# Delta rule stage: sums of squares taken in the convolution stage, triangular inputs built in the norm stage, outputs gated before they are normed

## The chip, the cores and the metric

One core of one Trainium2 chip runs the whole kernel as one program. The metric is the device time of one execution in microseconds (us), the median over runs. TensorE does the matrix products, VectorE and ScalarE the elementwise work (ScalarE also the functions such as silu, exp and ln), GpSimd further elementwise work, and SyncE issues most of the DMAs.

## The reference

The reference is one inference step of a two-layer decoder on 512 prompt tokens and 8 x 8 sample tokens. The change touches the gated delta rule of the second layer, which has 8 heads of width 128. Cut to what matters:

```python
def l2norm(x):
    xf = x.astype(jnp.float32)
    return xf * lax.rsqrt(jnp.sum(xf * xf, axis=-1, keepdims=True) + 1e-6)

qkv, z, b_raw, a_raw, dil = split_cols(h @ lp['w_in'], ...)
qkv, new_conv = causal_conv(qkv, conv_buf, lp['gdn_conv_w'], None)
qkv = jax.nn.silu(qkv).reshape(bsz, t, 3, GDN_HEADS, GDN_HEAD_DIM)
q = l2norm(qkv[:, :, 0]) * (GDN_HEAD_DIM ** -0.5)
k = l2norm(qkv[:, :, 1])
v = qkv[:, :, 2]
o, new_gdn = gated_delta(q, k, v, g, beta, s0, chunk)
o = rmsnorm(o, lp['gdn_norm_w']) * jax.nn.silu(z)
```

`gated_delta` builds, for each head and chunk, triangular matrices from the cumulative sum of g and from beta, inverts one, and carries a 128x128 state from chunk to chunk.

## The kernel before

All tiles hold one head's channel on each of the 128 partitions and the tokens along the free axis: 512 prompt tokens and 64 sample tokens, 576 in all. The eight heads go in two groups of four, p = 0 and 1. For each group four kinds of stage follow each other. A stage is a block in which every engine has its own instruction list, and all engines meet at its end.

1. `project_conv` projects and convolves 12 units (q, k and v of four heads). One unit is 48 matmuls of 288 columns into two PSUM banks, which `proj_matmuls` (L411) issues. ScalarE evacuates the unit with four copies (L791 to L794), VectorE forms the four convolution taps (L806 to L828), and ScalarE takes silu of the unit before (L778). The banks rotate over four units. In every second pass ScalarE also casts the next 1 MB chunk of weights (L259), and GpSimd subtracts to get the low half of it (L271). The layer before uses the same function for its own convolution.
2. `gdn_l2norm`, through `norm_over_partitions`, norms q and k, which are eight tiles. ScalarE squares four tiles (L2831). TensorE sums each over the partitions with a matrix of ones, in two matmuls of 512 and 64 columns (L2824, L2825). ScalarE takes the logarithm of all four (L2833, L2834). The same follows for the other four, and then four exponentials of two tiles each (L2838). VectorE multiplies each tile by its factor (L2854). At the start TensorE also turns the convolution state, VectorE copies it out (L2845), and SyncE stores it.
3. `gdn_pair` runs twice, on two heads each time. TensorE first spreads the rows of two inputs over the partitions (L3067, L3068): `UG`, the mask times g, and `IB`, the identity times beta. For the first pair GpSimd builds `UG` (L2945) and VectorE builds `IB` (L3013) at the start of the stage, and TensorE waits for them; for the second pair GpSimd builds both at the end of the first (L2961, L2962).
4. `gdn_norm`, also through `norm_over_partitions`, norms and gates four output tiles. VectorE multiplies each tile by its factor (L2865), and then by the weight and the gate (L2868).

The order of the work within an engine is the order in which its list is written. A semaphore that an instruction waits for holds up all that stands behind it in that list.

Of the kernel before, what the change touches and what calls it, by code (L numbers as in the profile page):

```python
# [15 lines left out]
F32 = mybir.dt.float32  # L16
# [726 lines left out]
def project_conv(nc, K, name, first, n_ch, HW, bias, SX, keep, work):  # L743
# [9 lines left out]
    last_chunk = first + n_ch // 2 - 1  # L753
    with stage(nc, f"{name}_raw", f"{name}_kept", f"{name}_tap", f"{name}_conv",
               f"{name}_silu", f"{name}_zero") as (block, raw_ready, kept, tap, conv_done, silu_done, zeroed):
# [11 lines left out]
        @block.tensor  # L767
        def _(pe):
            for u in range(n_ch):
                if u % 2 == 0:  # L770
                    W = split_wait(K, pe, first + u // 2)
                if u >= 4:
                    pe.wait_ge(raw_ready, 4 * (u - 3))
                proj_matmuls(K, pe, W, "T", u % 2, u % 4).then_inc(K.mm, 1)
# [5 lines left out]
        @block.scalar  # L780
        def _(act):
            for u in range(n_ch):
                if u % 2 == 0:
                    split_high(K, act, first + u // 2 + 1)
                act.wait_ge(K.mm, before + u + 1)
                if u >= 2:
                    act.wait_ge(conv_done, u - 1)
                    act.wait_ge(kept, u - 1)
                s = XC[:, u % 2, PW:].rearrange("p (b s) -> p b s", b=NB)
                b = 2 * (u % 4)  # L790
                act.copy(XC[:, u % 2, CONVK - 1:CONVK - 1 + HALF], K.PS[:, b, 0:HALF]).then_inc(raw_ready, 1)  # L791
                act.copy(XC[:, u % 2, CONVK - 1 + HALF:PW], K.PS[:, b + 1, 0:SEQ - HALF]).then_inc(raw_ready, 1)
                act.copy(s[:, :, CONVK - 1:], K.PS[:, b + 1, SEQ - HALF:HALF].rearrange("p (b s) -> p b s", b=NB)).then_inc(raw_ready, 1)
                act.copy(s[:, :, 0:CONVK - 1], HW[:, u, 0:NHIST].rearrange("p (b s) -> p b s", b=NB)).then_inc(raw_ready, 1)  # L794
                if u >= 1:
                    silu(act, u - 1)
            silu(act, n_ch - 1)
# [1875 lines left out]
def gdn(nc, K):  # L2673

    with ExitStack() as ctx:
# [11 lines left out]
        for p in range(2):  # L2687
            with ExitStack() as c2:
                SX = c2.enter_context(nc.sbuf_tensor(f"g_SX{p}", [P, 3 * HH, TP], F32))
                cols = gdn_cols(p)  # L2690
                with ExitStack() as c3:
                    keep = c3.enter_context(nc.sbuf_tensor(f"g_keep{p}", [P, 12, 27], F32))
                    project_conv(nc, K, f"gconv{p}", K.at["gconv"] + 6 * p, 12, HW[:, p], False, SX, keep, high)
                    gdn_l2norm(nc, K, SX, high, 2 * HH, HH, (keep, rows, cols))
                with ExitStack() as c3:
                    big = c3.enter_context(nc.sbuf_tensor(f"k_big{p}", [P, 8, TP], F32))
                    S = c3.enter_context(nc.sbuf_tensor(f"k_S{p}", [P, HH, P], F32))
                    for q in range(HH // 2):
                        gdn_pair(nc, K, C, SX, (high[:, 0:8 * TP].rearrange("p (s n) -> p s n", s=8), big[:]), S, q, HH * p)
                gdn_norm(nc, K, C, SX, high, HH, HH * p)  # L2700
# [95 lines left out]
def norm_over_partitions(nc, K, tiles, high, scale, apply, conv=None):  # L2796


    N = len(tiles)
    RS = high[:, 0:N * TOK].rearrange("p (s n) -> p s n", s=N)  # L2800
    with stage(nc, "squared", "summed", "logged", "rs_ready", "used", "kept_turned", "kept_out") as (
            block, squared, summed, logged, rs_ready, used, kept_turned, kept_out):
        if conv:
            keep, rows, cols = conv

            @block.sync
            def _(sp):
                sp.wait_ge(kept_out, 3)
                store_conv_state(K, sp, rows, K.o_gdn_conv_p[0], K.o_gdn_conv_s[0], cols)
        else:  # L2810
            @block.sync
            def _(sp):
                sp.wait_ge(K.state_out, 16 * K.n_state_out)

        @block.tensor
        def _(pe):
            if conv:
                turn_kept(K, pe, keep, 12).then_inc(kept_turned, 1)
            for i in range(N):
                pe.wait_ge(squared, i + 1)  # L2820
                if i == 4:
                    pe.wait_ge(logged, 2)
                c = i % 4
                pe.matmul(K.PS[:, c, :], K.ones[:], RS[:, i, 0:SEQ], start=True, stop=True)  # L2824
                pe.matmul(K.PS[:, 4, c * TS:(c + 1) * TS], K.ones[:], RS[:, i, SEQ:TOK], start=True, stop=True).then_inc(summed, 1)  # L2825

        @block.scalar
        def _(act):
            for b in range(0, N, 4):
                for i in range(b, b + 4):  # L2830
                    act.activation(RS[:, i, :], tiles[i], ACT.Square).then_inc(squared, 1)  # L2831
                act.wait_ge(summed, b + 4)
                act.activation(RS[:, b:b + 4, 0:SEQ], K.PS[:, 0:4, :], ACT.Ln, scale=scale, bias=K.eps[:]).then_inc(logged, 1)  # L2833
                act.activation(RS[:, b:b + 4, SEQ:TOK], K.PS[:, 4, 0:4 * TS].rearrange("p (s n) -> p s n", s=4), ACT.Ln,  # L2834
                               scale=scale, bias=K.eps[:]).then_inc(logged, 1)
            for i in range(0, N, 2):
                act.wait_ge(logged, 2 * (i // 4 + 1))
                act.activation(RS[:, i:i + 2, :], RS[:, i:i + 2, :], ACT.Exp, scale=-0.5).then_inc(rs_ready, 1)  # L2838

        @block.vector  # L2840
        def _(dve):
            if conv:
                dve.wait_ge(kept_turned, 1)
                for i in range(3):
                    dve.tensor_copy(rows[0:27, 512 * i:512 * (i + 1)], K.PS[0:27, 5 + i, :]).then_inc(kept_out, 1)  # L2845
            for i in range(N):
                dve.wait_ge(rs_ready, i // 2 + 1)
                apply(dve, i, RS[:, i, :]).then_inc(used, 1)


def gdn_l2norm(nc, K, SX, high, n, n_q, conv):

    tiles = [SX[:, i, 0:TOK] for i in range(n)]
    norm_over_partitions(nc, K, tiles, high, 1.0, lambda dve, i, rs: dve.scalar_tensor_tensor(  # L2854
        tiles[i], tiles[i], P ** -0.5 if i < n_q else 1.0, rs, ALU.mult, ALU.mult), conv)


def gdn_norm(nc, K, C, SX, high, n, h0):

    tiles = [SX[:, i, 0:TOK] for i in range(n)]  # L2860
    with ExitStack() as ctx:
        link = ctx.enter_context(nc.semaphore(f"norm_link{h0}"))

        def apply(dve, i, rs):
            dve.tensor_tensor(tiles[i], tiles[i], rs, ALU.mult).then_inc(link, 1)  # L2865
            dve.wait_ge(link, i + 1)
            y = K.YT[:, h0 + i, 0:TOK]
            return dve.scalar_tensor_tensor(y, tiles[i], C.nw[:, 0:1], y, ALU.mult, ALU.mult)  # L2868
        norm_over_partitions(nc, K, tiles, high, 1.0 / P, apply)
# [5 lines left out]
def gdn_pair(nc, K, C, SX, bigs, S, pair, h_base):  # L2875
# [8 lines left out]
    for a in range(2):  # L2884
# [4 lines left out]
        b.UG, b.IB = b.TT, b.LT  # L2889
# [27 lines left out]
    dve_steps = (([] if pair else ["IB"]) + ["DT", "LT1", "LT", "QKD", "TT0", "tok"]  # L2917
                 + [x for k in KS for x in ([("TM", k), ("TT", k)] if k < LEVELS - 1 else [("TT", k)])]
                 + [("S", t) for t in range(NT)] + ["VNm", "S0"])
    pool_steps = ([] if pair else ["UG"]) + ["L0"] + [("AL", k) for k in KS] + ["qg"]  # L2920
    at = [{s: i + 1 for i, s in enumerate(steps)} for steps in (pe_steps, act_steps, dve_steps, pool_steps)]
    PE, AC, DV, PO = at
    with stage(nc, "pe_0", "pe_1", "act_0", "act_1", "dve_0", "dve_1", "pool_0", "pool_1", "s0_in", "dve_link") as (
# [18 lines left out]
        def _(pool):  # L2942
            if pair == 0:
                for a, b in enumerate(B):
                    pool.tensor_tensor(t5(b.UG), K.U5, bc(C.g[:, :, b.h], 2, P), ALU.mult).then_inc(pools[a], 1)  # L2945
            for a, b in enumerate(B):
                pool.wait_ge(dves[a], DV["LT"])
                pool.tensor_tensor(t5(b.TT), t5(b.LT), bc(K.LV[:, 0, :], 1, TT), ALU.mult).then_inc(pools[a], 1)
# [9 lines left out]
            if not last_pair:  # L2958
                for a, b in enumerate(B):
                    pool.wait_ge(pes[a], PE["svn"])  # L2960
                    pool.tensor_tensor(t5(b.UG), K.U5, bc(C.g[:, :, b.h + 2], 2, P), ALU.mult)  # L2961
                    pool.tensor_tensor(t5(b.IB), bc(K.ident[:], 1, TT), bc(C.beta[:, :, b.h + 2], 2, P), ALU.mult)  # L2962
# [46 lines left out]
        def _(dve):  # L3009
            do = Chain(dve, dve_link)  # L3010
            if pair == 0:
                for a, b in enumerate(B):
                    dve.tensor_tensor(t5(b.IB), bc(K.ident[:], 1, TT), bc(C.beta[:, :, b.h], 2, P), ALU.mult).then_inc(dves[a], 1)  # L3013
# [51 lines left out]
        def _(pe):  # L3065
# [14 lines left out]
            for a, b in enumerate(B):  # L3080
                if pair == 0:
                    pe.wait_ge(pools[a], PO["UG"])
                wide(a, b.A, K.ones[:], b.UG).then_inc(pes[a], 1)
                if pair == 0:
                    pe.wait_ge(dves[a], DV["IB"])
# [705 lines left out]
```

## Time and profile before

| | us |
|---|---|
| median of 3 runs | 3017.64 (3016.84 to 3018.11) |
| the profiled execution's own time | 3013.33 |
| its span, first to last instruction | 3011.5 |
| busy: TensorE, VectorE, ScalarE, GpSimd | 2650.2, 1265.4, 940.2, 904.5 |
| mean granted TensorE clock | 0.929 of full speed |

The span is the time from the first to the last instruction of the profiled execution; its own time lies 1.8 us above it. Busy time adds up the instructions of an engine. The granted clock is the share of TensorE's full speed that the chip allowed.

### The profile page before, as it was taken

The numbers are of one execution on the slowest core, as the hardware profiler recorded it, in microseconds if no ns is written. First come the engines' busy times: TensorE is split into PE (matmuls) and PEld (weight loads), VectorE is DVE, ScalarE is ACT, GpSimd is POOL, SyncE is SP. The second block draws the span as 40 slices with busy tenths as digits, with TensorE's granted clock in tenths as the row PEclk, the third lists the DMA queues.
The fourth block names the chain that finished last, engine by engine and source line by source line (L and its number), as shares of the span: only waits on it lengthen the run. The fifth ranks groups of instructions, "written<-read, shape, count | busy, mean of one in ns | idle before, by whom it ended". The sixth has DMA issues, their size and how long they took to land. (4 is left out here: it accounts for less than half of the span.)

```text
span 3011.5 us, 47221 instructions
## 1 busy us (share of the span) xinstructions
PE 2650.2 (88%) x19663; PEld 2397.8 (80%) x19663; DVE 1265.4 (42%) x2531; ACT 940.2 (31%) x1719; POOL 904.5 (30%) x449
## 2 busy tenths in 40 slices
PE   5778889988989999978878787879998889899998
PEld 5745888655889999977867686769996569899997
DVE  5764411576343222253755375442104552522224
ACT  4242221465352212152322333222214543412122
POOL 2241221133254333352233133213321003633331
PEclk9987989899999999988988898889999989999998
DMA  4202255441222222222201020102322172222221
GB/s 147 73 15 77 77 93 132 147 214 51 57 56 85 85 84 85 84 75 61 73 15 31 30 74 15 30 17 84 92 80 79 33 211 81 67 81 78 82 84 60
DMA packets 217570, 232.93 MB, mean 77 GB/s; under 512 B 40780, under 2 KB 186668, under 8 KB 216750
## 3 DMA queue, kind: packets, MB, share of 16 engines
q1 hardware_dynamic: 215278, 229.66, 24.9%
q8 instruction: 156, 2.56, 0.3%
q10 hardware_dynamic: 2080, 0.25, 0.1%
q14 instruction: 56, 0.46, 0.0%
HBM read 207.93 MB, written 48.35 MB: 85 GB/s over the span
## 5 line engine op out<-in xcount | busy, mean ns | idle before, releaser
L271 POOL TENSOR_TENSOR WRr<-WR,WH 128x2048 fp32r<-128x2048 f32 (+3 forms) x98 | 443.3, 4523 | 828.8 <-ACT WH L259 828.8
L2206 PE MATMUL PS<-HHr,WRr 128*128 128x288 f32 x1104 | 327.9, 297 | 0.0
L411 PE MATMUL PS<-HHr,WH 128*128 128x288 f32 (+1 forms) x928 | 278.3, 300 | 49.5 <-PEq L97 49.5
L411 PE MATMUL PS<-YTr,WRr 128*128 128x288 f32 x1024 | 304.4, 297 | 0.0
L259 ACT CAST WH<-WR 128x2048 fp32r<-128x2048 f32 (+3 forms) x98 | 180.5, 1842 | 347.3 <-DMA WR<-in_mlp_w 188.1
L411 PE MATMUL PS<-YTr,lt_WX 128*128 128x288 f32 x1408 | 281.8, 295 | 0.0
L411 PE MATMUL PS<-HHr,WRr 128*128 128x288 f32 (+1 forms) x928 | 277.8, 299 | 0.0
L411 PE MATMUL PS<-HTr,WH 128*128 128x288 f32 (+1 forms) x928 | 277.7, 299 | 0.0
L271 POOL TENSOR_TENSOR WRr<-WR,lt_WX 128x2048 fp32r<-128x2048 f32 x35 | 162.0, 4629 | 234.1 <-ACT lt_WX L259 234.1
L411 PE MATMUL PS<-WH,HHr 128*128 128x256 f32 (+3 forms) x760 | 220.8, 291 | 13.0 <-PEq L97 13.0
L411 PEld LDWEIGHTS PS<-YTr,lt_WX 128*128 128x128 f32 x1408 | 227.3, 189 | 0.1
L2206 PE MATMUL PS<-HHr,WH 128*128 128x288 f32 x752 | 222.6, 296 | 1.7 <-POOL HTr L2194 1.1
L2206 PE MATMUL PS<-HTr,WH 128*128 128x288 f32 x752 | 221.9, 295 | 0.0
L411 PE MATMUL PS<-WRr,HHr 128*128 128x256 f32 (+3 forms) x760 | 217.8, 287 | 0.0
L411 PE MATMUL PS<-WH,HTr 128*128 128x256 f32 (+3 forms) x760 | 217.8, 287 | 0.0
L411 PEld LDWEIGHTS PS<-HHr,WH 128*128 128x128 f32 (+1 forms) x928 | 174.9, 188 | 52.5 <-issue 51.0
L2206 PEld LDWEIGHTS PS<-HHr,WRr 128*128 128x128 f32 x1104 | 209.0, 189 | 0.0
L411 PEld LDWEIGHTS PS<-YTr,WRr 128*128 128x128 f32 x1024 | 193.1, 189 | 0.0
L411 PEld LDWEIGHTS PS<-HTr,WH 128*128 128x128 f32 (+1 forms) x928 | 174.9, 188 | 1.5
L411 PEld LDWEIGHTS PS<-HHr,WRr 128*128 128x128 f32 (+1 forms) x928 | 174.6, 188 | 1.5
L2613 DVE TENSOR_TENSOR YT<-YT 128x576 f32<-128x576 f32 x64 | 55.0, 859 | 277.0 <-ACT YT L2503 266.3
L2628 DVE TENSOR_TENSOR lt_AHf<-lt_AHf,PS 128x576 f32<-128x576 f32 x96 | 72.5, 755 | 210.1 <-PE PS L411 210.1
(663 smaller groups left out, 6150.4 us busy)
## 6 DMA issues: line engine op xcount, KB each, us to landing
WR<-in_mlp_w SPq DMA_DIRECT2D x64, 1024.0 KB, 5.3
WR<-in_cd_w_in SPq DMA_DIRECT2D x34, 1024.0 KB, 5.4
out_dil_s<-in_cache_dil_kv SPq DMA_DIRECT2D x2, 7936.0 KB
WR<-in_ab_w_in SPq DMA_DIRECT2D x10, 1024.0 KB, 5.3
past_rows<-in_cache_nsa_kv SPq DMA_DIRECT2D x16, 256.0 KB, 3.4
WR<-in_ab_w_in SPq DMA_DIRECT2D x16, 256.0 KB, 4.2
WR<-in_nsa_ck_w SPq DMA_DIRECT2D x4, 1024.0 KB, 5.3
WR<-in_nsa_cv_w SPq DMA_DIRECT2D x4, 1024.0 KB, 5.7
```

The lines of the kernel that those rows point to most:

```text
L259: act.copy(high_slot(K, i, used), K.WR[:, n % RING, 0:used]).then_inc(K.hi, 1)
L271: pool.tensor_tensor(K.WRr[:, n % RING, 0:used], K.WR[:, n % RING, 0:used], high_slot(K, i, used).bitcast(F32), ALU.subtract).then_inc(K.l ...
L411: last = pe.matmul(out, a, b, start=(n == 0), stop=(n == 3 * len(terms) - 1))
L2206: last = pe.matmul(out, a[:, k, c], h[:, k, x], start=(n == 0), stop=(n == 3 * KT - 1))
L2613: dve.tensor_tensor(x, x, x, ALU.mult).then_inc(sq_done, 1)
L2628: dve.tensor_tensor(acc, acc, ps, ALU.add).then_inc(acc_done, 1)
```

## The change

The sums of squares of q and k move from the norm stage into the convolution stage. Behind silu of a unit ScalarE squares it into a new buffer `RS`. Behind the matmuls of unit u, TensorE sums the square of unit u - 3 into banks 6 and 7. ScalarE copies that sum back into `RS` in its next pass, and TensorE issues the next sum only when that copy is done. The projection's banks rotate over three units instead of four. The norm stage starts from the sums: four logarithms and four exponentials, each over two tiles.

GpSimd builds `UG` and `IB` of the first pair during the norm stage, in space that the pair's other tiles use later, and the first pair's own steps for them and TensorE's waits for them go. GpSimd's first product in the pair waits for one more event.

In the gating stage VectorE multiplies the outputs by weight and gate first and by the norm's factor second, and the exponentials come one tile at a time.

```diff
-def project_conv(nc, K, name, first, n_ch, HW, bias, SX, keep, work):
+def project_conv(nc, K, name, first, n_ch, HW, bias, SX, keep, work, RS=None):
...
+    n_sums, pairs = (0, 4) if RS is None else (RS.shape[1], 3)
     with stage(nc, f"{name}_raw", f"{name}_kept", f"{name}_tap", f"{name}_conv",
-               f"{name}_silu", f"{name}_zero") as (block, raw_ready, kept, tap, conv_done, silu_done, zeroed):
+               f"{name}_silu", f"{name}_zero", f"{name}_squared", f"{name}_summed", f"{name}_kept_sum") as (
+            block, raw_ready, kept, tap, conv_done, silu_done, zeroed, squared, summed, sum_kept):
...
-                if u >= 4:
-                    pe.wait_ge(raw_ready, 4 * (u - 3))
-                proj_matmuls(K, pe, W, "T", u % 2, u % 4).then_inc(K.mm, 1)
+                if u >= pairs:
+                    pe.wait_ge(raw_ready, 4 * (u - pairs + 1))
+                proj_matmuls(K, pe, W, "T", u % 2, u % pairs).then_inc(K.mm, 1)
+                if 0 <= u - 3 < n_sums:
+                    i = u - 3
+                    pe.wait_ge(squared, i + 1)
+                    if i:
+                        pe.wait_ge(sum_kept, i)
+                    pe.matmul(K.PS[:, 6, :], K.ones[:], RS[:, i, 0:SEQ], start=True, stop=True)
+                    pe.matmul(K.PS[:, 7, 0:TS], K.ones[:], RS[:, i, SEQ:TOK], start=True, stop=True).then_inc(summed, 1)
...
-                b = 2 * (u % 4)
+                b = 2 * (u % pairs)
...
                 if u >= 1:
                     silu(act, u - 1)
+                if 0 <= u - 1 < n_sums:
+                    act.wait_ge(silu_done, u)
+                    act.activation(RS[:, u - 1, :], SX[:, u - 1, 0:TOK], ACT.Square).then_inc(squared, 1)
+                if 0 <= u - 4 < n_sums:
+                    act.wait_ge(summed, u - 3)
+                    act.copy(RS[:, u - 4, 0:SEQ], K.PS[:, 6, :])
+                    act.copy(RS[:, u - 4, SEQ:TOK], K.PS[:, 7, 0:TS]).then_inc(sum_kept, 1)
             silu(act, n_ch - 1)
...
-                    project_conv(nc, K, f"gconv{p}", K.at["gconv"] + 6 * p, 12, HW[:, p], False, SX, keep, high)
-                    gdn_l2norm(nc, K, SX, high, 2 * HH, HH, (keep, rows, cols))
+                    RS = c3.enter_context(nc.sbuf_tensor(f"g_RS{p}", [P, 2 * HH, TOK], F32))
+                    project_conv(nc, K, f"gconv{p}", K.at["gconv"] + 6 * p, 12, HW[:, p], False, SX, keep, high, RS)
+                    gdn_l2norm(nc, K, SX, RS, HH, keep, rows, cols, C, gates_and_betas(high), HH * p)
...
+def gates_and_betas(high):
+
+    return [(high[:, (7 - 7 * a) * TP:(8 - 7 * a) * TP], high[:, (5 - 4 * a) * TP:(6 - 4 * a) * TP]) for a in range(2)]
+
+
+def gdn_l2norm(nc, K, SX, RS, n_q, keep, rows, cols, C, first, h0):
+
+
+    N = RS.shape[1]
+    with stage(nc, "logged", "rs_ready", "used", "kept_turned", "kept_out") as (
...
+            turn_kept(K, pe, keep, 12).then_inc(kept_turned, 1)
+
+        @block.gpsimd
+        def _(pool):
+            for a, (gates, betas) in enumerate(first):
+                g, b = (ap.rearrange("p (t n) -> p t n", n=P) for ap in (gates, betas))
+                pool.tensor_tensor(g, K.U5, bc(C.g[:, :, h0 + a], 2, P), ALU.mult)
+                pool.tensor_tensor(b, bc(K.ident[:], 1, TT), bc(C.beta[:, :, h0 + a], 2, P), ALU.mult)
+
+        @block.scalar
+        def _(act):
+            for i in range(0, N, 2):
+                act.activation(RS[:, i:i + 2, :], RS[:, i:i + 2, :], ACT.Ln, scale=1.0, bias=K.eps[:]).then_inc(logged, 1)
+            for i in range(0, N, 2):
+                act.wait_ge(logged, i // 2 + 1)
+                act.activation(RS[:, i:i + 2, :], RS[:, i:i + 2, :], ACT.Exp, scale=-0.5).then_inc(rs_ready, 1)
+
...
+            for i in range(N):
+                x = SX[:, i, 0:TOK]
+                dve.wait_ge(rs_ready, i // 2 + 1)
+                dve.scalar_tensor_tensor(x, x, P ** -0.5 if i < n_q else 1.0, RS[:, i, :], ALU.mult, ALU.mult).then_inc(used, 1)
...
+def gdn_norm(nc, K, C, SX, high, N, h0):
+
+
+    tiles = [SX[:, i, 0:TOK] for i in range(N)]
+    ys = [K.YT[:, h0 + i, 0:TOK] for i in range(N)]
+    RS = high[:, 0:N * TOK].rearrange("p (s n) -> p s n", s=N)
...
-            for b in range(0, N, 4):
-                for i in range(b, b + 4):
-                    act.activation(RS[:, i, :], tiles[i], ACT.Square).then_inc(squared, 1)
...
-            for i in range(0, N, 2):
-                act.wait_ge(logged, 2 * (i // 4 + 1))
-                act.activation(RS[:, i:i + 2, :], RS[:, i:i + 2, :], ACT.Exp, scale=-0.5).then_inc(rs_ready, 1)
+            for i in range(N):
+                act.activation(RS[:, i, :], tiles[i], ACT.Square).then_inc(squared, 1)
+            act.wait_ge(summed, N)
...
+            act.wait_ge(logged, 1)
+            for i in range(N):
+                act.activation(RS[:, i, :], RS[:, i, :], ACT.Exp, scale=-0.5).then_inc(rs_ready, 1)
...
-
-        def apply(dve, i, rs):
-            dve.tensor_tensor(tiles[i], tiles[i], rs, ALU.mult).then_inc(link, 1)
-            dve.wait_ge(link, i + 1)
-            y = K.YT[:, h0 + i, 0:TOK]
-            return dve.scalar_tensor_tensor(y, tiles[i], C.nw[:, 0:1], y, ALU.mult, ALU.mult)
-        norm_over_partitions(nc, K, tiles, high, 1.0 / P, apply)
+                dve.scalar_tensor_tensor(ys[i], tiles[i], C.nw[:, 0:1], ys[i], ALU.mult, ALU.mult).then_inc(gated, 1)
+            for i in range(N):
+                dve.wait_ge(gated, i + 1)
+                dve.wait_ge(rs_ready, i + 1)
+                dve.tensor_tensor(ys[i], ys[i], RS[:, i, :], ALU.mult).then_inc(used, 1)
...
-        b.UG, b.IB = b.TT, b.LT
+        b.UG, b.IB = (b.TT, b.LT) if pair else gates_and_betas(bigs[0].rearrange("p s n -> p (s n)"))[a]
...
-    dve_steps = (([] if pair else ["IB"]) + ["DT", "LT1", "LT", "QKD", "TT0", "tok"]
+    dve_steps = (["DT", "LT1", "LT", "QKD", "TT0", "tok"]
...
-    pool_steps = ([] if pair else ["UG"]) + ["L0"] + [("AL", k) for k in KS] + ["qg"]
+    pool_steps = ["L0"] + [("AL", k) for k in KS] + ["qg"]
...
-            if pair == 0:
-                for a, b in enumerate(B):
-                    pool.tensor_tensor(t5(b.UG), K.U5, bc(C.g[:, :, b.h], 2, P), ALU.mult).then_inc(pools[a], 1)
             for a, b in enumerate(B):
                 pool.wait_ge(dves[a], DV["LT"])
+                pool.wait_ge(pes[1], PE["BR"])
                 pool.tensor_tensor(t5(b.TT), t5(b.LT), bc(K.LV[:, 0, :], 1, TT), ALU.mult).then_inc(pools[a], 1)
...
-                    pool.tensor_tensor(t5(b.UG), K.U5, bc(C.g[:, :, b.h + 2], 2, P), ALU.mult)
-                    pool.tensor_tensor(t5(b.IB), bc(K.ident[:], 1, TT), bc(C.beta[:, :, b.h + 2], 2, P), ALU.mult)
+                    pool.tensor_tensor(t5(b.TT), K.U5, bc(C.g[:, :, b.h + 2], 2, P), ALU.mult)
+                    pool.tensor_tensor(t5(b.LT), bc(K.ident[:], 1, TT), bc(C.beta[:, :, b.h + 2], 2, P), ALU.mult)
...
-            if pair == 0:
-                for a, b in enumerate(B):
-                    dve.tensor_tensor(t5(b.IB), bc(K.ident[:], 1, TT), bc(C.beta[:, :, b.h], 2, P), ALU.mult).then_inc(dves[a], 1)
...
-                if pair == 0:
-                    pe.wait_ge(pools[a], PO["UG"])
                 wide(a, b.A, K.ones[:], b.UG).then_inc(pes[a], 1)
-                if pair == 0:
-                    pe.wait_ge(dves[a], DV["IB"])
                 wide(a, b.Bp, K.ones[:], b.IB).then_inc(pes[a], 1)
```

## Rows read from the trace of the kernel before

**Rows 1.** The page: its span and the first line of its part 1.

```profile
span 3011.5 us, 47221 instructions
...
PE 2650.2 (88%) x19663; PEld 2397.8 (80%) x19663; DVE 1265.4 (42%) x2531; ACT 940.2 (31%) x1719; POOL 904.5 (30%) x449
```

**Rows 2.** Windows, second convolution stage: busy by engine (instructions), clock, DMA share, GB/s.

```profile
1719.00:1785.00 66.00, 66.00 (x500) 66.00 (x499) 51.15 (x100) 25.24 (x58) 24.26 (x6) 1.00 0.26 81
```

**Rows 3.** Waits, second convolution stage: total us, times, longest.

```profile
ACT YT L791 <- PE PS L411: 44.1, 12, 6.1
```

**Rows 4.** Timeline of ScalarE, units 9 and 10: start, length, instruction, idle before.

```profile
1778.06 0.40 ACT L791 COPY YT<-PS 128x288 f32<-128x288 f32 x1 [3.38 <-PE PS L411]
...
1778.81 0.71 ACT L778 ACTIVATE g_SX<-YT 128x576 f32<-128x576 f32 x1
...
1784.42 0.40 ACT L791 COPY YT<-PS 128x288 f32<-128x288 f32 x1 [3.10 <-PE PS L411]
...
1786.72 0.69 ACT L778 ACTIVATE g_SX<-YT 128x576 f32<-128x576 f32 x1 [1.42 <-DVE YT L828]
```

**Rows 5.** Timeline of ScalarE, first norm stage.

```profile
1491.82 2.40 ACT L2831 ACTIVATE YT<-g_SX 128x576 f32<-128x576 f32 x4 [0.77 <-PEq L97]
1494.24 1.28 ACT L2833 ACT_TABLE_LOAD   x1
1500.32 1.97 ACT L2833 ACTIVATE YT<-PS,eps 128x2048 f32<-128x2048 f32 x1 [4.80 <-PE PS L2825]
...
1511.88 1.28 ACT L2838 ACT_TABLE_LOAD   x1
1513.18 4.32 ACT L2838 ACTIVATE YT<-YT 128x1152 f32<-128x1152 f32 x4
```

**Rows 6.** Timelines of VectorE, GpSimd and TensorE, norm stage's end and first pair.

```profile
1514.37 5.44 DVE L2854 SCALAR_TENSOR_TENSOR g_SX<-g_SX,YT 128x576 f32<-128x576 f32 x8 [17.89 <-ACT YT L2838]
...
1520.62 1.26 POOL L2945 TENSOR_TENSOR YT<-UN,g_g 128x640 f32<-128x640 f32 x1 [38.74 <-POOLq L97]
...
1521.94 2.08 PE L3067 MATMUL PS<-YT,ones 128*128 128x512 f32 x2 [12.44 <-POOL YT L2945]
```

**Rows 7.** Timelines of ScalarE and VectorE, first gating stage.

```profile
1704.62 2.22 ACT L2838 ACTIVATE YT<-YT 128x1152 f32<-128x1152 f32 x2
...
1705.82 0.76 DVE L2865 TENSOR_TENSOR g_SX<-g_SX,YT 128x576 f32<-128x576 f32 x1 [13.75 <-ACT YT L2838]
...
1711.18 0.82 DVE L2868 SCALAR_TENSOR_TENSOR YT<-g_SX,g_nw,YT 128x576 f32<-128x576 f32 x1
```

**Rows 8.** Timeline of GpSimd: inputs of the second pair.

```profile
1597.45 2.24 POOL L2962 TENSOR_TENSOR k_big<-ident,g_beta 128x640 f32<-128x640 f32 x1
```

**Rows 9.** Timeline of TensorE: two sums at the full clock.

```profile
1811.43 1.08 PE L2824 MATMUL PS<-YT,ones 128*128 128x512 f32 x2
...
1812.51 1.08 PE L2824 MATMUL PS<-YT,ones 128*128 128x512 f32 x2
```

**Rows 10.** Timeline of TensorE: first matmuls after three pauses.

```profile
1286.24 0.85 PE L411 MATMUL PS<-YTr,WH 128*128 128x288 f32 x2 [2.89 <-DVE lt_AHf L2635]
...
1807.53 1.68 PE L2824 MATMUL PS<-YT,ones 128*128 128x512 f32 x2 [2.99 <-ACT YT L2831]
...
2324.34 0.66 PE L3364 MATMUL PS<-d_spare,d_V 128*64 128x128 f32 x8 [2.07 <-DVE YT L3433]
```

**Rows 11.** Windows from the end of the same pauses.

```profile
1286.20:1289.20 3.00, 2.96 (x12) 2.96 (x13) 2.56 (x7) 1.77 (x4) 0.00 (x0) 0.51 0.00 0
1807.50:1811.50 4.00, 3.97 (x9) 2.10 (x10) 0.00 (x0) 1.70 (x3) 0.00 (x0) 0.57 0.00 0
2324.30:2328.30 4.00, 3.96 (x29) 2.37 (x29) 2.52 (x5) 0.98 (x3) 0.00 (x0) 1.00 0.02 6
```

**Rows 12.** Timelines of VectorE and GpSimd beside unit 9.

```profile
1782.07 4.62 DVE L828 SCALAR_TENSOR_TENSOR YT<-YT,g_HW 128x64 f32<-128x64 f32 x1
...
1781.39 5.21 POOL L271 TENSOR_TENSOR WRr<-WR,WH 128x2048 fp32r<-128x2048 f32 x1 [7.51 <-ACT WH L259]
```

More of the change, by code:

```diff
@@ L2793, in _ @@
                 dve.tensor_tensor(bef, betaf, eg[:], ALU.mult)
[L2796 to L2813, printed above, removed]
+def gates_and_betas(high):
+    return [(high[:, (7 - 7 * a) * TP:(8 - 7 * a) * TP], high[:, (5 - 4 * a) * TP:(6 - 4 * a) * TP]) for a in range(2)]
@@ L2815, in _ @@
+def gdn_l2norm(nc, K, SX, RS, n_q, keep, rows, cols, C, first, h0):
+    N = RS.shape[1]
+    with stage(nc, "logged", "rs_ready", "used", "kept_turned", "kept_out") as (
+            block, logged, rs_ready, used, kept_turned, kept_out):
+        @block.sync
+        def _(sp):
+            sp.wait_ge(kept_out, 3)
+            store_conv_state(K, sp, rows, K.o_gdn_conv_p[0], K.o_gdn_conv_s[0], cols)
         @block.tensor
         def _(pe):
-            if conv:
-                turn_kept(K, pe, keep, 12).then_inc(kept_turned, 1)
@@ L2819, in _ @@
[L2819 to L2825, printed above, removed]
+            turn_kept(K, pe, keep, 12).then_inc(kept_turned, 1)
[5 more added lines that the diff above has]
+                pool.tensor_tensor(b, bc(K.ident[:], 1, TT), bc(C.beta[:, :, h0 + a], 2, P), ALU.mult)
@@ L2827, in _ @@
         @block.scalar
         def _(act):
-            for b in range(0, N, 4):
-                for i in range(b, b + 4):
-                    act.activation(RS[:, i, :], tiles[i], ACT.Square).then_inc(squared, 1)
[L2832 to L2835, printed above, removed]
@@ L2841, in _ @@
         def _(dve):
[L2842 to L2845, printed above, removed]
+            dve.wait_ge(kept_turned, 1)
+            for i in range(3):
+                dve.tensor_copy(rows[0:27, 512 * i:512 * (i + 1)], K.PS[0:27, 5 + i, :]).then_inc(kept_out, 1)
             for i in range(N):
+                x = SX[:, i, 0:TOK]
                 dve.wait_ge(rs_ready, i // 2 + 1)
-                apply(dve, i, RS[:, i, :]).then_inc(used, 1)
@@ L2851, in gdn_l2norm @@
[L2851 to L2862, printed above, removed]
-        def apply(dve, i, rs):
-            dve.tensor_tensor(tiles[i], tiles[i], rs, ALU.mult).then_inc(link, 1)
-            dve.wait_ge(link, i + 1)
-            y = K.YT[:, h0 + i, 0:TOK]
-            return dve.scalar_tensor_tensor(y, tiles[i], C.nw[:, 0:1], y, ALU.mult, ALU.mult)
-        norm_over_partitions(nc, K, tiles, high, 1.0 / P, apply)
+                dve.scalar_tensor_tensor(x, x, P ** -0.5 if i < n_q else 1.0, RS[:, i, :], ALU.mult, ALU.mult).then_inc(used, 1)
@@ new lines, in gdn_norm, with _ @@
+def gdn_norm(nc, K, C, SX, high, N, h0):
+    tiles = [SX[:, i, 0:TOK] for i in range(N)]
+    ys = [K.YT[:, h0 + i, 0:TOK] for i in range(N)]
+    RS = high[:, 0:N * TOK].rearrange("p (s n) -> p s n", s=N)
+    with stage(nc, "squared", "summed", "logged", "rs_ready", "gated", "used") as (
+            block, squared, summed, logged, rs_ready, gated, used):
+        @block.sync
+        def _(sp):
+            sp.wait_ge(K.state_out, 16 * K.n_state_out)
+        @block.tensor
+        def _(pe):
+            for i in range(N):
+                pe.wait_ge(squared, i + 1)
+                pe.matmul(K.PS[:, i, :], K.ones[:], RS[:, i, 0:SEQ], start=True, stop=True)
+                pe.matmul(K.PS[:, 4, i * TS:(i + 1) * TS], K.ones[:], RS[:, i, SEQ:TOK], start=True, stop=True).then_inc(summed, 1)
+        @block.scalar
[3 more added lines that the diff above has]
+            act.wait_ge(summed, N)
+            act.activation(RS[:, :, 0:SEQ], K.PS[:, 0:N, :], ACT.Ln, scale=1.0 / P, bias=K.eps[:])
+            act.activation(RS[:, :, SEQ:TOK], K.PS[:, 4, 0:N * TS].rearrange("p (s n) -> p s n", s=N), ACT.Ln,
+                           scale=1.0 / P, bias=K.eps[:]).then_inc(logged, 1)
+            act.wait_ge(logged, 1)
+            for i in range(N):
+                act.activation(RS[:, i, :], RS[:, i, :], ACT.Exp, scale=-0.5).then_inc(rs_ready, 1)
+        @block.vector
+        def _(dve):
+            for i in range(N):
+                dve.scalar_tensor_tensor(ys[i], tiles[i], C.nw[:, 0:1], ys[i], ALU.mult, ALU.mult).then_inc(gated, 1)
+            for i in range(N):
+                dve.wait_ge(gated, i + 1)
+                dve.wait_ge(rs_ready, i + 1)
+                dve.tensor_tensor(ys[i], ys[i], RS[:, i, :], ALU.mult).then_inc(used, 1)
```

## The prediction

> **What bounds the kernel now.** I read the page first. TensorE is busy for 88% of the 3011.5 us span and runs matmuls in series almost everywhere [rows 1], so the question for each edited stage is whether TensorE or a chain of other engines sets its end. The stages answer differently.
>
> In the convolution stage TensorE sets it: between 1719 and 1785 us it was busy for all 66.00 us at a granted clock of 1.00, that is at 2.4 GHz, while ScalarE worked for 25.24 us [rows 2], and ScalarE spent 44.1 us of the stage waiting for TensorE [rows 3]. The timeline of ScalarE gives the period: it starts to evacuate unit 9 at 1778.06 and unit 10 at 1784.42, so a unit takes 6.36 us of TensorE and nothing else shows [rows 4]. Anything put into TensorE's queue here costs its full length, and any wait there does too.
>
> In the norm stage behind it (1491.8 to 1520.6) TensorE sets little: ScalarE squares four tiles, waits 4.80 us for sums, takes logarithms, squares four more, and only at 1513.18 starts the exponentials that VectorE multiplies by until 1519.81 [rows 5, 6]. The gating stage at 1693 us ends the same way, on VectorE behind ScalarE [rows 7].
>
> **What the change takes away.** The times below are for one head group; there are two (p = 0 and 1), so they are doubled at the end.
>
> *The norm stage.* Before, from the first square to the last product: 1491.82 to 1519.81 = 28.0 us. After, ScalarE begins with the logarithm's table load, 1.3 us, which the sums used to cover [rows 5]; then four logarithms on 128x1152. The trace has none of that shape; the exponentials of that shape took 4.32 us for four, and 1.97 us for 2048 elements (less 0.1 of overlap) gives the same to 0.2 us, so 4.35. Then the second table load, 1.3, the first exponential, 1.15, and eight products on VectorE in 5.44 [rows 5, 6]; with 0.06 of wake-up that is 13.6 us. Gain 14.4.
>
> GpSimd's four products for the first pair lie beside this: at 1.26 to 2.24 us each [rows 6, 8] they end 5 to 9 us into the stage, before the 13.6. Uncovered, they could hold VectorE's products up by under 1 us, since those begin at about 8.1 us. The DMAs of the convolution state go out on SP as before, and nothing behind them in this stage waits.
>
> *The first pair.* TensorE's first matmul of the pair waited for GpSimd until 1521.94, while GpSimd itself had started at 1520.62 [rows 6]; without it TensorE starts some 0.04 after the stage. Gain 1.3, and VectorE's first step waits for that matmul anyway. The new wait of GpSimd for the broadcasts is for work finished before VectorE's product that it already waits for, so it costs nothing.
>
> *The gating.* From the first exponential (1704.62) to the last product (1711.18 + 0.82) it took 7.4 us [rows 7]. After, the exponentials come one tile at a time; the first is done after 0.7 (half of a 1152-element one plus its fixed part), and four products of 0.76 follow: 3.75. The four gate products move under the sums of squares. Gain 3.65.
>
> Together 14.4 + 1.3 + 3.65 = 19.35 per group, 38.7 for both.
>
> **What it adds.** The eight sums go into TensorE's queue in the convolution stage. At the full clock one took 1.08 us (1811.43 to 1812.51) [rows 9]: 8 x 1.08 = 8.6.
>
> The wait matters more. There is one pair of banks for the sums, so sum i waits for the copy of sum i - 1. ScalarE makes that copy in its pass for unit i + 3, and that pass begins only when unit i + 3 has ended on TensorE. TensorE issues sum i right behind the same unit. So the copy cannot be there; TensorE stands, with all of unit i + 4 queued behind the wait, until ScalarE has evacuated the unit, taken silu of the one before, squared it and copied the sum. "Three units behind" makes the square early, not the copy.
>
> The length of that wait, from ScalarE's rows: wake-up 0.04; evacuation 0.75 (1778.06 to 1778.81) [rows 4]; silu 0.71, all of it, because the square reads its output; square 0.60 (four in 2.40) [rows 5]; the copy of 512 columns, between 0.40 for 288 [rows 4] and 1.97 for 2048 [rows 5], so 0.60, of which 0.10 overlaps the copy of 64, 0.24; TensorE's wake-up 0.06. That is 2.90. Sum 0 has no such wait. Sums 1 to 5 have it whole; sums 6 and 7 come when there is nothing left to square, and wait 2.17. Per group 5 x 2.90 + 2 x 2.17 = 18.8.
>
> Then the clock. The nearest row is a pause of 2.89 us in a long full-speed stretch of the same matmul form, ended by VectorE [rows 10]: in the 3.00 us after it the granted clock was 0.51, that is 1.2 GHz, so 1.47 us of work was lost. After a pause of 2.99 the mean of 4.00 us was 0.57, a loss of 1.72. After one of 2.07 it stayed at 1.00 [rows 10, 11]. I take 1.6 for each long wait and 1.0 for the two short ones, which lie between: 5 x 1.6 + 2 x 1.0 = 10.0. The bounds are 0 and 1.72 each.
>
> The Trainium skill, TensorE: Matmul & The Clock Gate, section Loop structure matters more than you think, says that copying a result out of PSUM at the end of each output tile does not break the engine's warmth. That holds where the next matmuls follow at once; the row of the 2.89 us pause, which a VectorE step ended, shows the clock falling. By the rule the 10.0 would be 0.
>
> Per group the change adds 18.8 + 8.6 + 10.0 = 37.4, for both 75 (74.9).
>
> Three further costs I set at nothing. Using three bank pairs instead of four lets TensorE run on until unit u - 3 is evacuated, and evacuation ends 1 us after a unit. The squares need no table load (in the norm stage, which they open behind silu, the first table load comes only with the logarithm) [rows 5]. ScalarE's cast of the next weights moves about 1.5 us later, and GpSimd's split of them (5.21 us) [rows 12] still ends 10 us after a unit's end, before the unit that needs them; if it did not, its excess would stand in full.
>
> The Trainium skill, ScalarE: Activation LUTs, section What ACT_TABLE_LOAD costs, puts a switch of table set at 2.66 us including a drain. Here a load took 1.28 and the work behind it began at once, as the rows of the norm stage show. By the page's figure two exposed loads would make the norm stage 2.8 us longer, 5.5 for both groups.
>
> **The sum.** 74.9 - 38.7 = +36.2. Against the profiled execution's own 3013.33 us that makes 3049.5. The median of the runs shown, 3017.64, lies 4.3 above it; I forecast a median, so 3017.64 + 36.2 = 3054. A difference under 0.2% (6 us) could not be told from no change.
>
> **The rivals.**
>
> *The clock holds.* The pauses cost their length and no more, as after the 2.07 us pause. Then 2 x (18.8 + 8.6) - 38.7 = +16, 3034. Against it: both pauses near 3 us lost the clock [rows 10, 11]. This is also where the skill's loop rule, cited above, would lead. Chance 0.12.
>
> *Silu is late too.* In every second unit silu now waits 1.42 us for a VectorE step held for 4.62 us while GpSimd's split runs [rows 4, 12]. If that stays, four of the seven waits grow by 1.42: 2 x 4 x 1.42 = +11, 3065; with longer slow stretches up to 3070. Against it: the split starts later and a unit's period grows to about 12 us, so VectorE should be done before. Chance 0.14.
>
> *The wait does not bite (faster).* If the previous sum's copy were in place when TensorE reaches the next sum, only the 17.3 us of sums remain: 17.3 - 38.7 = -21, 2996. It decides in favour of the change once wait and slow clock together stay under (38.7 - 17.3) / 14 = 1.5 us per sum. For it: ScalarE idles 44.1 us in the stage [rows 3]. Against it: the idling ends with the very event that the copy must follow, and evacuation and silu alone are 1.46. Chance 0.04.
>
> **How the numbers follow.** The forecast, slower at 3054 with 3044 to 3064 of its own from the clock's spread (1.47 to 1.72 for long waits, 0 to 1.72 for short ones), 0.15 on each of 14 copies and 2 us in the norm stages, has 0.70. The range 3034 to 3070 takes in the first two rivals. Slower by over 0.2% (above 3023.7) holds the forecast, the first two rivals and nearly all of what lies between them: 0.94. Faster: 0.04. Within 0.2%: 0.02.
>
> **What would show it.** In the changed profile: TensorE in the convolution stages waits, in front of the first matmul of a sum, for ScalarE's copy of the previous sum, 7 times per group, 2.2 to 2.9 us each, and the stage grows from 78 to about 115 us. The granted clock there falls from 1.00 to about 0.85. The norm stages shrink to about 14 us with a table load at their start, the first matmul of the pair follows without a wait for GpSimd, and the gating ends 4 us after its first exponential. No pauses in the convolution stage would make the main step wrong; pauses without slow matmuls behind them would make the clock's term wrong; pauses ended by VectorE's convolution through silu would point to the second rival.

## The result, and the profile after

The changed kernel took 3052.7 us in the median of 4 runs, against 3017.88 before in the same comparison: a ratio of 1.0124, with a 95% interval of 1.0105 to 1.0143. It is slower by about 37 us. The forecast was 3054, from 3034 to 3070.

The profiled execution took 3052.03 us. The waits of the two convolution stages (engine, line and tile that waited, engine and line waited for; total us, times, longest) have a row that was not there before:

```profile
PE PS L782 <- ACT g_RS L812: 19.1, 7, 2.9
...
PE PS L782 <- ACT g_RS L812: 19.7, 7, 3.5
```

L782 is the first matmul of a sum, L812 the copy of the previous one. The timeline of ScalarE in the first stage shows one whole pass and then only the start of each later one:

```profile
1455.37 0.40 ACT L800 COPY YT<-PS 128x288 f32<-128x288 f32 x1 [9.44 <-PE PS L411]
...
1456.12 0.71 ACT L787 ACTIVATE g_SX<-YT 128x576 f32<-128x576 f32 x1
1456.86 0.69 ACT L808 ACTIVATE g_RS<-g_SX 128x576 f32<-128x576 f32 x1
1457.45 0.56 ACT L811 COPY g_RS<-PS 128x512 f32<-128x512 f32 x1
1457.91 0.21 ACT L812 COPY g_RS<-PS 128x64 f32<-128x64 f32 x1
...
1465.98 0.40 ACT L800 COPY YT<-PS 128x288 f32<-128x288 f32 x1 [6.06 <-PE PS L411]
...
1476.60 0.40 ACT L800 COPY YT<-PS 128x288 f32<-128x288 f32 x1 [7.86 <-PE PS L411]
...
1488.76 0.40 ACT L800 COPY YT<-PS 128x288 f32<-128x288 f32 x1 [7.60 <-PE PS L411]
...
1502.28 0.40 ACT L800 COPY YT<-PS 128x288 f32<-128x288 f32 x1 [10.77 <-PE PS L411]
...
1513.80 0.40 ACT L800 COPY YT<-PS 128x288 f32<-128x288 f32 x1 [7.68 <-PE PS L411]
...
1523.69 0.40 ACT L800 COPY YT<-PS 128x288 f32<-128x288 f32 x1 [7.85 <-PE PS L411]
```

The copy ends at 1458.12, 2.75 us after the pass began, and ScalarE then has time to spare. Before, a unit came every 6.36 us [rows 4]. Now the intervals are 10.6, 10.6, 12.2, 13.5, 11.5 and 9.9 us. TensorE beside it, the sum that follows the pass above and the first of the two with the short wait:

```profile
1458.27 1.10 PE L782 MATMUL PS<-g_RS,ones 128*128 128x512 f32 x2 [2.94 <-ACT g_RS L812]
...
1504.47 1.81 PE L782 MATMUL PS<-g_RS,ones 128*128 128x512 f32 x2 [2.23 <-ACT g_RS L812]
```

The windows of the two convolution stages without their first 6 us, and then of 4 us behind two of the long waits (length; busy us and instructions of TensorE, its weight loads, VectorE, ScalarE, GpSimd; granted clock, DMA share, GB/s):

```profile
1414.00:1523.60 109.60, 90.45 (x580) 83.67 (x578) 44.38 (x110) 35.41 (x82) 23.59 (x6) 0.92 0.16 49
1736.00:1851.40 115.40, 95.73 (x577) 87.49 (x575) 48.46 (x110) 35.50 (x82) 23.56 (x6) 0.87 0.15 46
...
1458.20:1462.20 4.00, 3.93 (x26) 3.48 (x27) 1.45 (x4) 1.73 (x1) 2.20 (x1) 1.00 0.49 168
...
1491.60:1495.60 4.00, 3.94 (x11) 2.94 (x12) 1.44 (x4) 0.00 (x0) 0.00 (x0) 0.50 0.00 0
```

TensorE was busy for all of such a stretch before, at 1.00 [rows 2]. Behind one wait of 2.94 us the clock stayed at 2.4 GHz, behind another of the same length it was at 1.2 GHz.

From the first to the last projection matmul the two stages took 78.7 and 77.9 us before and take 115.7 and 121.4 now: 80.5 us more. The rest gave back about as much as was forecast. The first norm stage on ScalarE, VectorE, GpSimd and TensorE:

```profile
1529.47 1.28 ACT L2843 ACT_TABLE_LOAD   x1 [0.78 <-PEq L97]
1530.77 4.69 ACT L2843 ACTIVATE g_RS<-g_RS,eps 128x1152 f32<-128x1152 f32 x4
1535.48 1.28 ACT L2846 ACT_TABLE_LOAD   x1
1536.77 4.33 ACT L2846 ACTIVATE g_RS<-g_RS 128x1152 f32<-128x1152 f32 x4
...
1537.97 5.44 DVE L2856 SCALAR_TENSOR_TENSOR g_SX<-g_SX,g_RS 128x576 f32<-128x576 f32 x8 [3.81 <-ACT g_RS L2846]
...
1533.16 1.27 POOL L2838 TENSOR_TENSOR YT<-ident,g_beta 128x640 f32<-128x640 f32 x1
...
1544.22 2.04 PE L3090 MATMUL PS<-YT,ones 128*128 128x512 f32 x2 [11.98 <-PEq L97]
```

From the table load to the last product it is 13.9 us. Before, with the squares and sums still in the stage, it was 28.0 from the first square to the last product [rows 5, 6]. GpSimd is done at 1534.4, before VectorE's products begin, and TensorE starts the pair without waiting for it. The gating stage:

```profile
1725.64 2.40 ACT L2888 ACTIVATE YT<-YT 128x576 f32<-128x576 f32 x4
...
1726.43 2.76 DVE L2897 TENSOR_TENSOR YT<-YT 128x576 f32<-128x576 f32 x4 [8.96 <-ACT YT L2888]
```

It ends 3.55 us after its first exponential, where it took 7.4 [rows 7].

### The profile page after: what moved, and what is told of

Read it like the earlier page. It is cut to its first block and busy times, and to the rows that moved or that the text cites. A ratio compares the mean times of both kernels' runs of the same rounds, so it can differ in the third digit from the quotient of the medians.

```text
span 3050.2 us, 47285 instructions
## 1 busy us (share of the span) xinstructions
PE 2666.2 (87%) x19663; PEld 2409.5 (79%) x19663; DVE 1238.4 (41%) x2527; ACT 951.4 (31%) x1755; POOL 903.8 (30%) x453
## 5 line engine op out<-in xcount | busy, mean ns | idle before, releaser
L411 PE MATMUL PS<-HHr,WH 128*128 128x288 f32 (+1 forms) x928 | 286.3, 309 | 41.9 <-PEq L97 41.9
L411 PEld LDWEIGHTS PS<-HHr,WH 128*128 128x128 f32 (+1 forms) x928 | 181.2, 195 | 44.9 <-issue 43.4
```

The costliest lines, as they stand in the source:

```text
L411: last = pe.matmul(out, a, b, start=(n == 0), stop=(n == 3 * len(terms) - 1))
```

## The experiments

Each diff is against the changed kernel. Ratios are to the kernel before, run on the same chip.

**The copy ahead of the evacuation.** The three lines that copy a sum move in front of the pass's wait; nothing else.

```diff
                     split_high(K, act, first + u // 2 + 1)
+                if 0 <= u - 4 < n_sums:
+                    act.wait_ge(summed, u - 3)
+                    act.copy(RS[:, u - 4, 0:SEQ], K.PS[:, 6, :])
+                    act.copy(RS[:, u - 4, SEQ:TOK], K.PS[:, 7, 0:TS]).then_inc(sum_kept, 1)
                 act.wait_ge(K.mm, before + u + 1)
...
-                if 0 <= u - 4 < n_sums:
-                    act.wait_ge(summed, u - 3)
-                    act.copy(RS[:, u - 4, 0:SEQ], K.PS[:, 6, :])
-                    act.copy(RS[:, u - 4, SEQ:TOK], K.PS[:, 7, 0:TS]).then_inc(sum_kept, 1)
```

> ScalarE copies the sum of the pass before ahead of its wait for the next unit; banks, sums and all else stay as changed. My theory (TensorE stands because the copy is queued behind the evacuation of a unit that has only just ended): the 14 waits and the slow clock behind them go, and only 17.3 us of sums remain against 38.7 us of gains, so about 3018 - 21 = 2997 us, with no pause of TensorE in the convolution stage and a stage of about 78 + 8.6 = 87 us. Rival A (a single pair of banks for the sums, or three pairs for the units instead of four, is what makes TensorE wait): the pauses stay and the time stays near 3053. Rival B (the sums themselves cost far more than 1.08 us each between projections): about 3010 to 3030 without pauses.

Measured: 3000.22 us, ratio 0.9915 (0.9885 to 0.9945), and 0.9934 (0.9913 to 0.9955) in a second comparison. The window of its first convolution stage:

```profile
1416.00:1498.00 82.00, 82.00 (x586) 77.94 (x584) 53.00 (x110) 36.32 (x84) 24.45 (x6) 1.00 0.21 65
```

TensorE is busy for all of it, at 1.00. The two stages take 87.8 and 86.7 us, 17.9 more than before, which is 1.12 us for each of the 16 sums. The banks are the same and the pauses are gone, so rival A falls; the sums cost what was taken for them, so rival B falls too. Whether a second pair of banks for the sums, with the copy left where it was, would have ended the waits as well was not tried.

**The wait filled.** TensorE works during the wait on matmuls whose results are overwritten unread; everything the kernel needs is still computed.

```diff
                     if i:
+                        pe.wait_ge(raw_ready, 4 * (u - 1))
+                        for _ in range(5 if i < 6 else 4):
+                            pe.matmul(K.PS[:, 2 * ((u + 1) % pairs), 0:HALF], K.ones[:], RS[:, i, 0:HALF], start=True, stop=True)
                         pe.wait_ge(sum_kept, i)
```

> Ahead of each wait for a copied sum TensorE runs five (for the last two sums four) extra fp32 matmuls of 288 columns, some 2.7 us (2.2 us), into banks that the next unit overwrites; their results are used nowhere. The wait keeps its length, only TensorE is busy in it. My theory (10 us per group are lost because the granted clock falls behind each pause): the projection's matmuls run at a granted clock of 1.00 throughout, and the time falls by about 20 us, from 3053 to about 3033. Rival (the matmuls behind the wait are slow for another reason, or the clock does not depend on these pauses): no change, 3053, or more if the extra matmuls run longer than the wait.

Measured: 3044.21 us, ratio 1.0066 (1.0048 to 1.0084). Against the changed kernel's 1.0124 that is 0.6%, or 17 us, less, where about 20 were expected. The timeline of TensorE at one wait, and the window of the stage:

```profile
1471.46 2.59 PE L783 MATMUL PS<-g_RS,ones 128*128 128x288 f32 x10
1474.46 1.12 PE L785 MATMUL PS<-g_RS,ones 128*128 128x512 f32 x2 [0.42 <-ACT g_RS L815]
```

```profile
1421.00:1522.90 101.90, 99.42 (x649) 89.48 (x647) 44.44 (x110) 35.38 (x82) 23.44 (x6) 1.00 0.17 52
```

The sum still waits for the copy, but only 0.42 us of that is idle, and the clock stays at 1.00. The stages take 108.2 and 107.6 us, 21.3 less together than in the changed kernel. That is the price of the clock: a copy still ends 2.75 us after its pass began, so the waits are as long as before, and only what TensorE does in them differs.

**Four units behind.** Every sum is issued one unit later, its copy one pass later.

```diff
-                if 0 <= u - 3 < n_sums:
-                    i = u - 3
+                if 0 <= u - 4 < n_sums:
+                    i = u - 4
...
-                if 0 <= u - 4 < n_sums:
-                    act.wait_ge(summed, u - 3)
+                if 0 <= u - 5 < n_sums:
+                    act.wait_ge(summed, u - 4)
...
+            if n_sums:
+                act.wait_ge(summed, n_sums)
...
             silu(act, n_ch - 1)
```

> Each sum is issued behind unit i + 4 instead of i + 3, its copy one pass later too, and the last copy stands behind the last unit. My theory (the wait is for the copy of the previous sum, which always sits one pass behind the sum, however far the sum trails): the waits stay at 2.2 to 2.9 us and the time stays within 8 us of the changed kernel's 3053 (the last sum now ends behind the last unit, and one wait more is a short one). Rival (three units are too few for the square to be ready): the waits go, about 2997.

Measured: 3040.05 us in a single run, against 3020.74 before on the same chip. The waits of its two stages:

```profile
PE PS L782 <- ACT g_RS L812: 18.4, 7, 2.9
```

```profile
PE PS L782 <- ACT g_RS L812: 18.4, 7, 2.9
```

The 7 waits are all there, so the distance of the sum from its unit is not the cause. The bound on the time did not hold: it is 13 us under 3053, and the bound was 8. From the first to the last projection matmul the two stages took 113.2 and 111.0 us, 13 less together. About half of that is the last wait and sum of each group, which now lie behind the last unit, where TensorE had paused for 5.9 us anyway. The other half goes with shorter slow stretches: 9 of the 14 waits had one behind them, against 10, and only two of these lasted as long as the longest, against four.

**The copy right behind the evacuation.** The copy's lines move ahead of silu and the square.

```diff
+                if 0 <= u - 4 < n_sums:
+                    act.wait_ge(summed, u - 3)
+                    act.copy(RS[:, u - 4, 0:SEQ], K.PS[:, 6, :])
+                    act.copy(RS[:, u - 4, SEQ:TOK], K.PS[:, 7, 0:TS]).then_inc(sum_kept, 1)
                 if u >= 1:
                     silu(act, u - 1)
...
-                if 0 <= u - 4 < n_sums:
-                    act.wait_ge(summed, u - 3)
-                    act.copy(RS[:, u - 4, 0:SEQ], K.PS[:, 6, :])
-                    act.copy(RS[:, u - 4, SEQ:TOK], K.PS[:, 7, 0:TS]).then_inc(sum_kept, 1)
```

> ScalarE copies the sum right behind the evacuation of the unit, ahead of silu and the square. My theory (the wait is the sum of ScalarE's steps ahead of the copy): each wait shrinks to 0.04 + 0.75 + 0.6 + 0.2 + 0.06 = about 1.6 us, which is 10 x 1.35 + 4 x 0.65 = 16 us less. If the granted clock still falls behind a pause of 1.6 us that is all: about 3036. If it holds at 1.00, as it did behind the one shortest pause shown, another 20 us go: about 3016. Rival (the wait has a length of its own, whatever stands ahead of the copy): 3053.

Measured: 3025.18 us, ratio 1.0003 (0.9983 to 1.0022), 36 us less than the changed kernel by the ratios. The waits of its first stage, and the windows of both:

```profile
PE PS L782 <- ACT g_RS L807: 11.6, 7, 1.7
```

```profile
1423.00:1518.00 95.00, 83.43 (x584) 77.95 (x583) 44.43 (x110) 35.48 (x82) 23.66 (x6) 1.00 0.18 56
1729.00:1823.10 94.10, 82.53 (x578) 77.06 (x576) 44.44 (x110) 35.48 (x82) 23.96 (x6) 1.00 0.18 57
```

All 14 waits are 1.65 us, as ScalarE's steps up to the end of the copy add up, and none of them costs any clock. So the second branch of the expectation holds: its 3016 is a ratio of 0.9994, inside the interval, and the first branch's 3036, 1.006, lies outside. With 23.2 us of waits the gains are just eaten up.

**The other two parts alone.** The sums stay in the norm stage as before; the early triangular inputs and the early gating stay as changed.

```diff
-                    project_conv(nc, K, f"gconv{p}", K.at["gconv"] + 6 * p, 12, HW[:, p], False, SX, keep, high, RS)
+                    project_conv(nc, K, f"gconv{p}", K.at["gconv"] + 6 * p, 12, HW[:, p], False, SX, keep, high)
...
             turn_kept(K, pe, keep, 12).then_inc(kept_turned, 1)
+            for i in range(N):
+                pe.wait_ge(squared, i + 1)
...
+            for b in range(0, N, 4):
+                for i in range(b, b + 4):
+                    act.activation(RS[:, i, :], SX[:, i, 0:TOK], ACT.Square).then_inc(squared, 1)
...
```

> The sums of squares stay in the norm stage as before; the early triangular inputs and the early gating stay as changed. This measures those two parts alone. My theory: 2 x (1.3 + 3.65) = 9.9 us less than before, a ratio of 0.9967, the norm stage as long as before (28 us), no pause in the convolution stage. Rival (GpSimd's four products in the norm stage hold VectorE's or ScalarE's work up): the norm stage grows by 1 to 5 us per group and the time stays within 3 us of before.

Measured: 3007.84 us, ratio 0.9948 (0.9929 to 0.9968), 16 us less than before, where 10 were expected; the expected ratio lies just inside the interval. In its trace TensorE's pause ahead of the first pair falls from 12.44 us to 11.1 in both groups, and the gating stage by 3.8 and 4.1 us, as worked out. So the rival, in which GpSimd's products hold up the norm stage, falls. The pairs are 6.4 us shorter too, most of it in the first pair of the second group, which took 82.0 us against 86.0. The granted clock was 0.90 there and 0.86 before. The version with the copy right behind the evacuation has the same pair code and took 86.0 us at 0.86, so I don't put that down to these two parts. The trace as a whole can't settle the 16 us: its span is only 1.8 us shorter, because the stretch ahead of the edited stages, with no edit in it, took 10.4 us longer in this execution.

**The copy first, and the last four sums late.** To the first experiment this adds a second pair of banks for the sums (units rotate over two pairs) and issues the last four sums behind the last unit. `keep_sum` is the copy of a sum out of its pair of banks.

```diff
-    n_sums, pairs = (0, 4) if RS is None else (RS.shape[1], 3)
+    n_sums, pairs, late = (0, 4, 0) if RS is None else (RS.shape[1], 2, 4)
...
+            def add_up(i):
+                at = 4 + 2 * (i % 2)
+                pe.wait_ge(squared, i + 1)
+                if i > 1:
+                    pe.wait_ge(sum_kept, i - 1)
...
+                if 0 <= u - 3 < n_sums - late:
+                    add_up(u - 3)
+            for i in range(n_sums - late, n_sums):
+                add_up(i)
...
+                if 0 <= u - 4 < n_sums - late:
+                    keep_sum(act, u - 4)
                 act.wait_ge(K.mm, before + u + 1)
...
+            for i in range(n_sums - late, n_sums - 1):
+                keep_sum(act, i)
             silu(act, n_ch - 1)
+            if late:
+                keep_sum(act, n_sums - 1)
```

> The copy stands ahead of the evacuation, the units rotate over two pairs of banks, the sums over the two others, and the last four sums are issued behind the last unit, where TensorE had a pause of 5.9 us before the norm stage. My theory: against the version that only moves the copy (ratio 0.9915), four sums of 1.08 us per group leave TensorE's queue, and the last copy stands behind the last silu and costs about 0.8 us: 2 x 3.5 = 7 us less, a ratio near 0.989. Rival (the late copies hold up the last silu, which VectorE releases only 4.3 us behind the last unit): the end of the stage grows by 3 us or more per group and the ratio stays at 0.9915 or above.

Measured: 2993.81 us, ratio 0.9918 (0.9897 to 0.9938). The timeline of ScalarE at the end of the stage:

```profile
1494.42 0.59 ACT L793 COPY g_RS<-PS 128x512 f32<-128x512 f32 x1 [0.68 <-PE PS L777]
1494.90 0.22 ACT L794 COPY g_RS<-PS 128x64 f32<-128x64 f32 x1
1495.25 0.68 ACT L798 ACTIVATE g_SX<-YT 128x576 f32<-128x576 f32 x1
1495.84 0.57 ACT L793 COPY g_RS<-PS 128x512 f32<-128x512 f32 x1
```

The last silu begins 0.03 us after VectorE's last step (1494.94 + 0.28), so the late copies don't hold it up; one copy stands behind it. The end of the stage grew by 0.6 us per group, not by the rival's 3. But the ratio missed the expected 0.989 and could not be told from the first experiment's on another chip, so both ran once more side by side.

> The version that only moves the copy once more, on one chip with the version that also moves the last four sums, because their ratios from two chips (0.9915 and 0.9918) can't be compared at 7 us. Expected again near 0.9915 of before.

> Beside the version that only moves the copy. In the traces its convolution stages, up to the start of the norm stage, are 4.2 and 3.6 us shorter. My theory: that shows in the time as well, about 8 us or 0.26% less than the other. Rival (something behind the stage gives it back): the two are equal within 2 us.

Measured: 3001.02 us, ratio 0.9934 (0.9913 to 0.9955), and 2990.34 us, ratio 0.9908 (0.9885 to 0.9930). The difference of 0.26% is the 8 us that was expected, but the intervals overlap, so the times alone don't show it. The traces show 7.8 us up to the start of the pairs. They also show another 6.3 in the pairs, whose code is the same: three of the four ran at a mean granted clock of 0.85 in the version that only moves the copy, and all four at 0.88 in the other. In both traces of each version the pairs took the same time to 0.1 us, so as far as two traces each can tell this goes with the version and not with the run; why, the runs do not show. Both versions beat the kernel before, the second by 0.9%.

## Why the prediction was right, point by point

**The wait.** TensorE waited 7 times per group, 2.94 us where 2.90 was worked out and 2.23 where it was 2.17, and the 14 waits add up to 38.8 us against 37.7. The experiments that move the copy show that, with one pair of banks for the sums, its place behind the evacuation is the cause: moved ahead the wait is gone, moved halfway it is 1.65, and a greater distance of the sum leaves it as it is.

**The sums.** A pass with a wait of 2.94 us and no loss of clock takes 10.61 us; 10.61 - 2.94 - 6.36 leaves 1.31 for the sum where 1.08 was taken. A sum behind a wait thus costs 0.23 more, a term that the prediction does not have, and it makes about 20.6 us for both groups against 17.3. Without waits it was 17.9, as in the first experiment. With waits of 1.65 us and the full clock a pass took 9.33, which leaves 1.32, so the 0.23 is not the slow clock's.

**The clock.** The intervals less the waits, sums and units leave 7.7 us in the first group and 13.4 in the second, 21 together; 20.0 was forecast, and filling the waits gave back 21.3. The total was right but its bounds were not: a single wait cost nothing, about 1.5 or about 2.9 us, where 1.72 was named as the most. In the second group the passes began 14.1, 13.6, 12.1, 12.2, 13.5, 11.5 and 9.9 us apart. The long waits came to 1.8 us on average and the short ones to 0.8, against 1.6 and 1.0. That an average of such steps lay near two values read off single pauses is in part luck. The granted clock of the stages was 0.92 and 0.87, where about 0.85 was named. The rival in which the clock holds falls for waits of 2.9 us, and holds for those of 1.65.

The Trainium skill's loop rule (TensorE: Matmul & The Clock Gate, section Loop structure matters more than you think) is for matmuls that follow the copy out of PSUM at once. Where they did, in the first experiment, the granted clock was 1.00, as the rule has it. In the changed kernel they waited for the copy, and there the 21 us were lost.

**Silu late.** Once, at the first wait of the second group, VectorE's last step was held for 4.70 us beside GpSimd's split, and silu came 0.43 us late:

```profile
1766.00 0.68 ACT L787 ACTIVATE g_SX<-YT 128x576 f32<-128x576 f32 x1 [0.43 <-DVE YT L844]
...
1761.27 4.70 DVE L844 SCALAR_TENSOR_TENSOR YT<-YT,g_HW 128x64 f32<-128x64 f32 x1
```

This is the second rival's mechanism in one of its eight places: the first wait of the second group, which follows passes that are still short. The other 13 waits were 2.94 or 2.23 us long, so silu was in time there, as the argument against the rival said.

**The gains.** From the last projection matmul to the first of the pair the pause shrank by 15.4 and 14.9 us; 15.7 was forecast. The four logarithms took 4.69 us where 4.35 was taken from other rows. The gating stage gave 3.8 and 4.0 against 3.65. A table load took 1.28 us, and the work before and behind it stood within 0.02 us of it. The Trainium skill's 2.66 us for a switch with its drain (ScalarE: Activation LUTs, section What ACT_TABLE_LOAD costs) does not show here.

**The sum.** 80.5 us more in the convolution stages and 38.1 less behind them make +42.4; the span grew by 38.7. The pairs took 5.2 us less, and the code that was not edited 1.4 more. Most of the 5.2 lies in the first pair of the second group, here before and after:

```profile
1826.20:1912.20 86.00, 78.99 (x524) 67.92 (x524) 43.62 (x53) 19.84 (x46) 32.66 (x21) 0.86 0.06 16
...
1872.00:1954.90 82.90, 75.94 (x524) 65.09 (x524) 41.45 (x51) 19.88 (x46) 30.81 (x20) 0.89 0.06 17
```

The prediction has no term for the pairs' clock. So the mechanism was right, but that the time came within 2 us of 3054 was luck: the convolution stages came out 5.6 us dearer than forecast, and the pairs, with their clock, some 5 us cheaper.

## What to carry to other kernels

When one engine's result must be copied out before its next one may start, ask which event the copy is queued behind on the copying engine. If that is the same event that the next result follows, a single buffer gives no overlap, however far the work trails. Moving three lines within one engine's list turned a loss of 1.2% into a gain of 0.7 to 0.9%.

A stage that an engine fills completely is a poor place for more of that engine's work. Its end, where the engine pauses for others, was nearly free: there four sums cost 0.6 us per group, and within the stage 4.2 to 4.8.

## What the runs showed of the hardware that was not expected

Behind 14 pauses of 1.65 us TensorE kept 2.4 GHz every time. Behind pauses of 2.2 and 2.9 us, in the same loop and in the same execution, it kept it four times of 14 and ran at 1.2 GHz for a while ten times, and the loss came in steps of about 0, 1.5 and 2.9 us rather than as one price. Of the four pauses of 2.2 us two cost clock, and of the ten longer ones eight. What decides between them the runs do not show.
